# Weights stored in HBM in the order of their SBUF tiles

**Profile.** How to read it: one execution, slowest core, us unless ns; L and a number is a source line. 1 busy time by engine, 2 the same in 40 slices (tenths; PEclk the granted TensorE clock), 3 DMA queues, 4 the chain that set the end, 5 groups by cost and what they waited for, 6 DMA issues and landing times.

```text
span 2760.4 us, 43454 instructions; the slowest of 8 cores (2729.7 to 2760.4 us)
## 1 busy us (share of the span) xinstructions
PE 2393.3 (87%) x16224; PEld 1262.5 (46%) x16224; DVE 1388.4 (50%) x2818; ACT 1393.0 (50%) x2382; POOL 308.9 (11%) x422
## 2 busy tenths in 40 slices
PE   5777777776999999999968787778779999999998
PEld 3544445453444444444435454444534444444444
DVE  6667667776335632223127676667653364222212
ACT  5777767785224753144228677677742264112111
POOL 1110101020110011011011111010201101100100
PEclk9888889995999999999989888899769999999999
DMA  8699898898545998367267879988974368853632
GB/s 171 91 142 143 128 145 132 144 141 146 87 46 122 233 143 113 106 118 102 73 84 122 132 133 127 150 125 144 151 149 57 35 183 179 115 107 95 77 46 99
DMA packets 835293, 333.65 MB, mean 121 GB/s; under 512 B 714250, under 2 KB 804876, under 8 KB 835084
## 3 DMA queue, kind: packets, MB, share of 16 engines
q1 hardware_dynamic: 633580, 240.16, 43.8%
q0 software_dynamic: 201504, 90.72, 28.1%
HBM read 233.26 MB, written 33.55 MB: 97 GB/s over the span
## 4 chain that ended last, share of the span: by engine, by line
PE 55%; DMA 18%; SPq 11%; ACT 8%; issue 5%; DVE 4%; POOL 0%; DVEq 0%; ACTq 0%; POOLq 0%
PE ps L1171 21%; DMA probt<-prob 14%; PE ps L1186 11%; SPq L1737 9%; PE ps L1106 8%; ACT prob L1260 5%; PE ps L1125 4%; PE ps L999 3%; PE ps L1029 3%; PE ps L974 2%; SPq L1747 2%; DMA xin<-x 2%; PE ps L1040 1%; DVE tst L1364 1%; DVE srow L1481 1%
## 5 line engine op out<-in xcount | busy, mean ns | idle before, releaser
L1171 PE MATMUL ps<-reg,wgu 128*128 128x512 bf16 x2816 | 612.3, 379 | 2.3 <-DMA wgu<-w_up 2.3
L1260 ACT ACTIVATE prob<-srow,negmax 128x1536 bf16<-128x1536 f32 (+15 forms) x340 | 476.8, 1414 | 139.1 <-DVE srow L1481 117.4
L999 PE MATMUL ps<-vv,probt 128*128 128x129 bf16 (+1 forms) x4352 | 313.3, 225 | 255.5 <-DMA probt<-prob 249.7
L974 PE MATMUL ps<-qk,qk 80*128 80x512 bf16 (+3 forms) x1280 | 401.9, 391 | 42.0 <-DVE srow L1481 30.1
L1481 DVE TENSOR_SCALAR_CACHE_REDUCE srow<-ps 128x1024 f32<-128x1024 f32 (+7 forms) x340 | 376.6, 1109 | 100.1 <-PE ps L974 75.6
L999 PEld LDWEIGHTS ps<-vv,probt 128*128 128x128 bf16 x4352 | 256.4, 108 | 372.8 <-DMA probt<-prob 331.4
L1171 PEld LDWEIGHTS ps<-reg,wgu 128*128 128x128 bf16 x2816 | 274.4, 98 | 329.3 <-issue 3.2
L1600 DVE TENSOR_TENSOR actT<-ps,sg 128x512 bf16<-128x512 f32 x176 | 121.7, 692 | 410.9 <-PE ps L1171 395.3
L1186 PE MATMUL ps<-Wd,actT 128*128 128x512 bf16 x1408 | 306.5, 379 | 3.9 <-DVE actT L1600 3.9
L1029 PE MATMUL ps<-reg,wsl 128*128 128x512 bf16 x1024 | 301.2, 407 | 1.3 <-ACT qk L1246 1.0
L1348 ACT ACTIVATE sg<-ps 128x512 f32<-128x512 f32 x176 | 105.2, 598 | 373.3 <-PE ps L1171 373.0
(11 more groups left out here) (108 smaller groups left out, 2633.3 us busy)
## 6 DMA issues: line engine op xcount, KB each, us to landing
xin<-x SPq DMA_DIRECT2D x51, 512.0 KB, 4.6
wgu<-w_gate POOLq DMA_DIRECT2D x44, 512.0 KB, 7.8
wgu<-w_up POOLq DMA_DIRECT2D x44, 512.0 KB, 10.1
x1s<-tst SPq DMA_DIRECT2D x32, 512.0 KB, 3.2
xin<-x1s SPq DMA_DIRECT2D x32, 512.0 KB, 4.1
y<-tst SPq DMA_DIRECT2D x32, 512.0 KB, 2.9
wsl<-w_in POOLq DMA_DIRECT2D x48, 256.0 KB, 9.4
Wd<-w_down POOLq DMA_DIRECT2D x22, 512.0 KB, 12.8
```

Of the source, the lines that this page charges most:

```text
L974: ins = e.matmul(ps[:, bank, 0:c1 - c0], lhsT=q[0:80, qt * 128:(qt + 1) * 128], rhs=kx[0:80, c0:c1], start=True, stop=not diagonal)
L999: ins = e.matmul(acc[:, c0:c0 + w], lhsT=PT[r.cls][r.pt_slot][:, kt, :], rhs=VV[g % 2][:, kt, v0:v0 + w], start=(a == 0 and kt == 0), stop ...
L1171: ins = e.matmul(ps[:, b0 + up, :], lhsT=wg[:, kc, w0:w0 + 128], rhs=h2T[:, kc, cs], start=(kc == 0), stop=(kc == 7))
L1260: ins = e.activation(out=PROB[r.cls][r.prob_slot][:, 0:r.width], in_=SROW[r.cls][r.s_slot][:, 0:r.width], func=AF.Exp, scale=-1.0, bias=NM ...
```

**Old kernel.**

| what | value |
|---|---|
| median of 3 runs | 2756.84 us (2752.35 to 2763.1) |
| profiled execution | 2761.96 us |
| its span (slowest core) | 2760.4 us |
| spans of the 8 cores | 2729.7 to 2760.4 us |
| TensorE busy | 2393.3 us, 87% |
| stage 60 to 690 us, attention of sequence 1 | TensorE 481.29 of 630 us, clock 0.85, DMA share 0.89 |
| stage 690 to 840 us, merge | TensorE 150.00 of 150 us, clock 0.99, DMA share 0.48 |
| stage 925 to 1415 us, feed-forward | TensorE 484.13 of 490 us, clock 1.00, DMA share 0.61 |
| issue of two `wsl` loads of three DMAs (timeline of GpSimd) | 140.08 and 297.00 us |
| waits of the chain for `probt` that begin within 17 us of a `wsl` or `wm` issue and last over 8 us | 13, from 8.60 to 17.33 us, together 163.89 us |
| GpSimd's DMA queue (q0) | 201504 packets, 90.72 MB |

**Reference program.**

```python
def reference(x, ...):
    h = rms_norm(x, norm_mix_pre_g[l])
    proj = h @ w_in[l]                        # 1024 x 5120
    mq, mk, mv, dq, dk, dv, ga, gb = jnp.split(proj, split_at, axis=-1)
    ya = moba_attention(heads(mq), heads(mk), heads(mv), moba_slopes)    # 8 heads, block-sparse
    yb = diff_attention(...)                                            # 4 heads, two softmaxes each
    merged = (jax.nn.sigmoid(ga) * (ya @ w_branch_a[l])
              + jax.nn.sigmoid(gb) * (yb @ w_branch_b[l]))
    x = x + rms_norm(merged @ w_out[l], norm_mix_post_g[l])
    h = rms_norm(x, norm_ffn_pre_g[l])
    f = (jax.nn.silu(h @ w_gate[l]) * (h @ w_up[l])) @ w_down[l]        # 2816 wide
    return x + rms_norm(f, norm_ffn_post_g[l])
```

**Change tried.** The host stores the weights as eight blocks of group weights, eight of merge weights and eleven of gate and up weights, each in the order in which the SBUF tile holds it. A group's three loads become one, a merge slice's four become one, a gate and up slice's two become one; the very first group keeps three loads, with a semaphore each. The `wsl` tile holds q, k and v one after the other instead of side by side, and the matmuls' slices follow; the values that TensorE waits for follow the number of loads. All loads stay on GpSimd's queue, at the same places in its program. The host's work isn't part of the time.

```diff
-    w_in = din("w_in", [D, 5120])
-    w_a = din("w_branch_a", [512, D])
-    w_b = din("w_branch_b", [512, D])
+    w_grp = din("w_groups", [8, 128, 3, 8, 128])
+    w_mrg = din("w_merge", [8, 128, 24, 128])
     w_out = din("w_out", [D, D])
-    w_gate = din("w_gate", [D, DFF])
-    w_up = din("w_up", [D, DFF])
+    w_gu = din("w_gate_up", [NFP, 128, 8, 512])
...
-    WSL = [ar.alloc("wsl", [128, 8, 384], BF16)]
+    WSL = [ar.alloc("wsl", [128, 3, 8, 128], BF16)]
...
-        e.wait_ge(s_wsl[g % 2], 48 * (4 * seq + g // 2 + g % 2))
+        e.wait_ge(s_wsl[g % 2], 16 * (4 * seq + g // 2 + g % 2))
...
-                    ins = e.matmul(ps[:, bank, :], lhsT=w[:, kc, w0:w0 + 128], rhs=hT[:, kc, c * 512:(c + 1) * 512],
+                    ins = e.matmul(ps[:, bank, :], lhsT=w[:, i3, kc, :], rhs=hT[:, kc, c * 512:(c + 1) * 512],
...
-        def group_weights(g, s_w):
-            a0 = 12 + g // 2 if is_diff(g) else g // 2
+        def first_weights():
             for i3 in range(3):
-                e.dma_start(out=WSL[g % 2][:, :, i3 * 128:(i3 + 1) * 128],
-                            in_=w_in_r4[:, :, a0 + 4 * i3, :]).then_inc(s_w[i3], 16)
+                e.dma_start(out=WSL[0][:, i3, :, :], in_=w_grp[0, :, i3, :, :]).then_inc(s_wf[i3], 16)
+
+        def group_weights(g):
+            e.dma_start(out=WSL[g % 2][:], in_=w_grp[g]).then_inc(s_wsl[g % 2], 16)
...
         def merge_weights(j):
-            wm, js = WM[j % 2], 128 * j
-            e.dma_start(out=wm[:, 0:4, :], in_=w_a_r[:, :, js:js + 128]).then_inc(s_wm[j % 2], 16)
-            e.dma_start(out=wm[:, 4:8, :], in_=w_b_r[:, :, js:js + 128]).then_inc(s_wm[j % 2], 16)
-            e.dma_start(out=wm[:, 8:16, :], in_=w_in_r[:, :, 3072 + js:3072 + js + 128]).then_inc(s_wm[j % 2], 16)
-            e.dma_start(out=wm[:, 16:24, :], in_=w_in_r[:, :, 4096 + js:4096 + js + 128]).then_inc(s_wm[j % 2], 16)
+            e.dma_start(out=WM[j % 2][:], in_=w_mrg[j]).then_inc(s_wm[j % 2], 16)
 
         def gate_up_weights(fp):
-            w = WGU[fp % 2]
-            e.dma_start(out=w[:, :, 0:256], in_=w_gate_r[:, :, 256 * fp:256 * fp + 256]).then_inc(s_wgu[fp % 2], 16)
-            e.dma_start(out=w[:, :, 256:512], in_=w_up_r[:, :, 256 * fp:256 * fp + 256]).then_inc(s_wgu[fp % 2], 16)
+            e.dma_start(out=WGU[fp % 2][:], in_=w_gu[fp]).then_inc(s_wgu[fp % 2], 16)
...
+def group_weight_blocks(w):
+    blocks = w[:, 0:3072].reshape(8, 128, 24, 128)
+    out = np.empty((8, 128, 3, 8, 128), np.float32)
+    for g in range(8):
+        a0 = 12 + g // 2 if is_diff(g) else g // 2
+        for i3 in range(3):
+            out[g, :, i3] = blocks[:, :, a0 + 4 * i3, :].transpose(1, 0, 2)
+    return out
```

More of the change, by code:

```diff
@@ L638, in build @@
     x1s = nc.dram_tensor("x1s", [nseq, T, D], F32).ap()
[L640 to L643, removed]
     w_out_r = w_out.rearrange("(kc p) n -> p kc n", p=128)
-    w_gate_r = w_gate.rearrange("(kc p) n -> p kc n", p=128)
-    w_up_r = w_up.rearrange("(kc p) n -> p kc n", p=128)
     w_down_r = w_down.rearrange("(f p) n -> p f n", p=128)
@@ L703, in build @@
     VV.append(ar.alloc("vv", [128, 16, 130], BF16))
-    WSL.append(ar.alloc("wsl", [128, 8, 384], BF16))
+    WSL.append(ar.alloc("wsl", [128, 3, 8, 128], BF16))
     SROW_C = ar.alloc("srow", [128, 1024], F32)
@@ L1026, in attention_pass @@
                         weights_landed(e, seq, g)
-                w0 = 0 if kind == "q" else 128
+                i3 = "qk".index(kind)
                 for kc in (2 * part, 2 * part + 1):
-                    ins = e.matmul(ps[:, bank, :], lhsT=w[:, kc, w0:w0 + 128], rhs=hT[:, kc, c * 512:(c + 1) * 512],
+                    ins = e.matmul(ps[:, bank, :], lhsT=w[:, i3, kc, :], rhs=hT[:, kc, c * 512:(c + 1) * 512],
                                    start=(kc == 0), stop=(kc == 7))
@@ L1040, in attention_pass @@
                     ins = e.matmul(ps[:, bank, i * 128:(i + 1) * 128], lhsT=hT[:, kc, tt * 128:(tt + 1) * 128],
-                                   rhs=w[:, kc, 256:384], start=(kc == 0), stop=(kc == 7))
+                                   rhs=w[:, 2, kc, :], start=(kc == 0), stop=(kc == 7))
                     if part == 0 and kc == 0 and free:
@@ L1048, in attention_pass @@
                     for h in range(2):
-                        ins = e.matmul(ps[:, bank, 0:8], lhsT=w[:, kc, 128:256], rhs=hsx[:, h, kc, :],
+                        ins = e.matmul(ps[:, bank, 0:8], lhsT=w[:, 1, kc, :], rhs=hsx[:, h, kc, :],
                                        start=(kc == 0 and h == 0), stop=(kc == 7 and h == 1))
@@ L1102, in program_pe @@
                     if c == 0:
-                        e.wait_ge(s_wm[j % 2], 64 * (4 * seq + j // 2 + 1))
+                        e.wait_ge(s_wm[j % 2], 16 * (4 * seq + j // 2 + 1))
                     for half in range(2):
@@ L1163, in program_pe @@
                     if what % 4 == 0:
-                        e.wait_ge(s_wgu[fp % 2], 32 * GU_USE(seq, half, fp))
+                        e.wait_ge(s_wgu[fp % 2], 16 * GU_USE(seq, half, fp))
                     if what < 2:
@@ L1633, in next_weights @@
                 made(e, seq, ("ks", g - 2))
-            group_weights(g, [s_wsl[g % 2]] * 3)
+            group_weights(g)
         def bias_rows(seq, g):
@@ L1675, in diff_outputs @@
             ins.then_inc(s_dy, 1)
-        group_weights(0, s_wf)
+        first_weights()
         e.wait_ge(s_hn, 8)
@@ L1720, in program_pool @@
                 e.wait_ge(s_tr, 16 * (seq + 1))
-                group_weights(0, [s_wsl[0]] * 3)
+                group_weights(0)
         all_end(e)
@@ L1831, in GU_USE, with merge_weight_blocks, gate_up_weight_blocks @@
     return per * (2 * seq + half) + fp // 2 + 1
+def group_weight_blocks(w):
[6 more added lines that the diff above has]
+    return out
+def merge_weight_blocks(w, wa, wb):
+    out = np.empty((8, 128, 24, 128), np.float32)
+    for j in range(8):
+        cs = slice(128 * j, 128 * j + 128)
+        out[j, :, 0:4] = wa[:, cs].reshape(4, 128, 128).transpose(1, 0, 2)
+        out[j, :, 4:8] = wb[:, cs].reshape(4, 128, 128).transpose(1, 0, 2)
+        out[j, :, 8:16] = w[:, 3072:4096][:, cs].reshape(8, 128, 128).transpose(1, 0, 2)
+        out[j, :, 16:24] = w[:, 4096:5120][:, cs].reshape(8, 128, 128).transpose(1, 0, 2)
+    return out
+def gate_up_weight_blocks(wg, wu):
+    out = np.empty((NFP, 128, 8, 512), np.float32)
+    for fp in range(NFP):
+        cs = slice(256 * fp, 256 * fp + 256)
+        out[fp, :, :, 0:256] = wg[:, cs].reshape(8, 128, 256).transpose(1, 0, 2)
+        out[fp, :, :, 256:512] = wu[:, cs].reshape(8, 128, 256).transpose(1, 0, 2)
+    return out
 def kernel(x, norm_mix_pre_g, w_in, w_branch_a, w_branch_b, lam_q1, lam_k1, lam_q2, lam_k2,
@@ L1840 @@
     shared = {
-        "w_in": f32(w_in)[0], "w_branch_a": f32(w_branch_a)[0], "w_branch_b": f32(w_branch_b)[0],
-        "w_out": f32(w_out)[0], "w_gate": f32(w_gate)[0], "w_up": f32(w_up)[0], "w_down": f32(w_down)[0],
+        "w_groups": group_weight_blocks(f32(w_in)[0]),
+        "w_merge": merge_weight_blocks(f32(w_in)[0], f32(w_branch_a)[0], f32(w_branch_b)[0]),
+        "w_gate_up": gate_up_weight_blocks(f32(w_gate)[0], f32(w_up)[0]),
+        "w_out": f32(w_out)[0], "w_down": f32(w_down)[0],
         "norm_mix_pre_g": f32(norm_mix_pre_g), "norm_mix_post_g": f32(norm_mix_post_g),
```

**Predicted.** Attention was taken as bound by DMA transposes waiting behind weight loads, merge and feed-forward by TensorE. 39 us from thirteen waits, 4 us from the first load and about as much from the first feed-forward load: 47 us, 2710 us (2660 to 2752).

**After the run.** The kernel now needs 0.65% less time.

The changed kernel takes 2738.81 us, the median of five runs, against 2755.11 us for five runs of the kernel before. The ratio of the two kernels is 0.9935, with a 95% interval of 0.9914 to 0.9956: 18 us, 0.65%, faster. Runs in which the cores of a die had a lower granted clock are left out of every ratio here, so a ratio can differ from that of the medians.

What follows compares the result with a forecast made beforehand.

Steps and rivals of the forecast that it cites:

- the DMA transposes that attention waits for: Attention stages: the chain's longest waits are for DMA transposes of the probabilities, the longest right behind a weight load.
- each of thirteen transposes behind a load: Attention: eleven waits behind projection loads and two behind merge loads, 164 us in sum, each lose about 3 us, 39 us.
- the price of a load as 7.8 us: Group load beside transposes: 6694 packets in 17 us, 2.5 ns each, so the load costs 7.8 us of all engines.
- 4 to 5 us: Price by bytes of a 1.5 MB load, estimated from the w_out load: at most 8.5 us, probably 4 to 5 us.
- That TensorE waits 12.65 and 16.04 us for a transpose: Attention: behind loads issued at 140.1 and 297.0 us, TensorE waits this long for transposes from 143.3 and 300.2 us.
- The sum beside it: The thirteen attention waits sum to 164 us, claimed as 112 us above thirteen usual landings.
- thirteen usual landings: Yardstick for the thirteen attention waits: a transpose's median landing is 3.7 us.
- The strongest counter-case: Long packets hold engines, each of thirteen waits grows 3 us: 2796, less 8 us, 2788 us; held less likely; slower 0.09.
- the first load: Kernel start: the first weight load, 18.54 us on the chain, has 4 KB runs then and may lose 4 us.
- The first feed-forward load: Start of feed-forward: its first weight load may lose about as much as the kernel's first load, 4 us.
- merge and feed-forward proper: Merge and feed-forward stages: bound by TensorE, so they gain nothing.

**Why the prediction was wrong.**

The direction was right, and so was the place: faster, by long runs, in the attention stages. The size wasn't: 47 us were forecast and 18 us came. The main cause of those 18 us is the length of the unbroken runs in HBM from which the group and merge weights are loaded. With these loads cut into 512 B runs again, and the single DMAs, the new tile and the long runs of the feed-forward weights kept, the kernel took 2757.49 us, 0.9992 of the kernel before, where runs of 12 KB gave 0.9919 on the same chip.

- **That the changed loads act on the DMA transposes that attention waits for** held. Of the 20.9 us by which the eight cores ended earlier on average 19.2 us are in the two attention stages.
- **That each of thirteen transposes behind a load would be 3 us shorter, 39 of the 47 us,** is the step that failed. It took the price of a load as 7.8 us, by counting its packets beside those of the transposes at 2.5 ns each, and put 4 to 5 us in its place. The load itself did get quicker by as much: it lands in 9.6 us with 12 KB runs and in 13.5 us with 512 B runs. But the thirteen rows in the chain only fell from 163.9 to 153.1 us, 0.8 us for each. By run length alone it is much the same: fourteen group loads and four merge loads in the attention stages brought 14.8 us between 512 B and 12 KB, 0.8 us for each, or 18.3 us and 1.0 us for each when counted from the first projection matmul, which starts at 23.7 us with 512 B runs and at 27.2 us with long ones. With the 4.9 to 5.2 us that the bytes of a load cost (below), a load in 512 B runs costs about 6 us, an estimate, and not 7.8 us, and one in 12 KB runs some 5 us and not 4 to 5 us.
- **That TensorE waits 12.65 and 16.04 us for a transpose** was a misreading under the same step. These rows of the chain run from a transpose's issue to its landing. In the 12.65 us TensorE idled for 4.74 and 1.73 us and worked on other matmuls around that, and its longest idle stretch for a transpose in the kernel before was 9.8 us. So a transpose can land sooner without TensorE gaining as much: inside the thirteen rows its idle time fell from 107.9 to 103.6 us, and over the whole span, on the slowest cores, from 249.7 to 236.7 us. The sum beside it was off as well: the thirteen stood 116 us above thirteen usual landings of 3.7 us, not 112 us; the forecast doesn't use it.
- **What the 7.8 us overlooked** is that the short packets of the two queues overlap. In the 17 us that they were counted in, the load's share of the engines' time was 68% and the transposes' 69%, 137% together; adding packets up as if each took its turn alone prices them too high. With long runs the two hardly overlap: around one load the transposes got 74 packets in 6 us, where before 1674 had passed in 6 us. So engine time that the load gave up may in part be time it had shared. That this is where the missing 2 us for each load went is read from these windows and wasn't isolated by a run; the transposes' packets also overlap among themselves, with a share of 152.4% in the 3 us behind that load.
- **The floor is bytes.** With 23 of 24 parts of the bytes of twelve group loads left out, but the same number of DMAs and packets, the cores ended 62.4 us earlier on average (58 us over several executions): the bytes of a load in 128 long packets still cost 4.9 to 5.2 us. Half the bytes left out brought 23.6 us. Cutting packets leaves this alone. The forecast's 4 to 5 us rested on a guess, that half of the output projection weights' 11.3 us is start and queueing; they are issued in pairs of 2 MB loads, and the second of a pair landed 7.1 and 6.3 us after the first, which would make 4.7 to 5.3 us for 1.5 MB.
- **The strongest counter-case, that long packets would shut the transposes out and make every wait 3 us longer,** is seen in part: they are shut out, and the transposes behind the merge loads do take longer, 15.30 us where it was 11.97 us on the slowest cores. But the kernel still gains, and turns aren't what it lacks: runs of 2 KB let 691 transpose packets through in 6 us, the load landed in 9.9 us, and the kernel was no faster than before, 0.9987 of its time, against 0.9919 with 12 KB on that chip. Why 12 KB is better than 2 KB stays open.
- **That the first load would give 4 us** failed. The weights land earlier, but the rows of x, loaded at the same time, then come last (15.7 us to landing, before 9.6 us): the chain starts with 18.78 us for them, and the first projection matmul starts at 27.2 us instead of 25.6 us, in the mean of the cores. The first feed-forward load was put in with as much: that stage got 3 us shorter, from 491.4 to 488.4 us, some 2 us of it, in the mean of the cores, an idle time of TensorE before an early gate and up slice that is gone (2.3 us on the slowest core).
- **That merge and feed-forward proper gain nothing** held: 168.4 and 168.5 us for merge, 460.5 and 460.3 us for the second feed-forward, though a slice's load in merge went from 3072 runs to 128, and in the feed-forward from 2048 to 128.

The Trainium skill, page "DMA: Bandwidth & Descriptors", section Specifications, names 512 B as the least transfer for line rate. The runs here agree in part: the kernel's time changed by only 0.65% in all, but the load itself landed in 13.5 us with 512 B runs and in 9.6 us with 12 KB runs; that the bf16 side of those short runs was 256 B is a difference no run here separates. The Trainium skill, same page, section "Queues, rings and completion order", says that an engine goes round the queues and drains a whole packet of descriptors before it switches; the 20 and 54 transpose packets in two stretches of 3 us beside a load of eight long runs an engine agree with that.

**What to carry to other kernels.**

Price a load that competes with other DMAs by leaving its bytes out, not by dividing a window's time by its packets: shares that add up to more than 100%, 137% here, say that packets overlap, so that packet counts can't be added up as costs. Read a DMA row of the chain as the time from issue to landing, and look up how long the engine behind it really stood idle: 6.5 of 12.65 us here. Where runs are 512 B already, longer ones made the load itself quicker, 13.5 to 9.6 us, but what waited beside it got 0.8 to 1.0 us of that. What paid more here was fewer bytes, 58 to 62 us for twelve loads; a moment at which nobody waits for the load would be another way, not tried here. And when the first load of a kernel gets quicker, see what lands last then.

**What was not expected of the hardware.**

A load of 128 packets of 12 KB left the transposes only 20 and 54 packets in two stretches of 3 us, when 1669 pass in the 3 us before it, and yet it cost the kernel 0.8 to 1.0 us less than the same load in 3072 packets that took turns. Who got the turns decided which transfer waited, and mattered little for the kernel's time. And the price of a load isn't proportional to its bytes: on the mean of the cores' ends, the first half of the bytes taken away brought 23.6 us, all but a twenty-fourth 62.4 us.
